# Eight gate sums moved beside the last tile of chunk attention, merge weights in six half-sized slots, and the last output rows issued by SyncE

**Profile.** The page is one execution under the profiler, slowest core; times in us unless marked ns, Lnnn a source line. Parts: engine busy times, 40 slices in busy tenths (PEclk is TensorE's granted clock), DMA queues, the critical chain, the costliest instruction groups (busy, mean ns, idle before and its releaser), DMA issues.

```text
span 3246.7 us, 55174 instructions; the slowest of 8 cores (3219.2 to 3246.7 us)
## 1 busy us (share of the span) xinstructions
PE 3061.8 (94%) x19099; PEld 1501.0 (46%) x19474; DVE 1363.0 (42%) x2357; ACT 1428.0 (44%) x1989; POOL 160.1 (5%) x313
## 2 busy tenths in 40 slices
PE   3999999999999999799999988899999999999997
PEld 1444444444444555455555544444444444444443
DVE  4224545325317777622333334533335324343312
ACT  3122424435215667778777866741232224223211
POOL 0000100001002000011111000000001000000101
PEclk9999999999999999999999999999999999999999
DMA  9979775544543111699989346427426623732312
GB/s 260 207 180 249 206 206 177 162 121 141 128 131 80 29 42 42 105 131 140 147 133 139 91 132 179 137 70 219 153 87 191 207 95 126 224 121 84 130 62 88
DMA packets 157243, 450.66 MB, mean 139 GB/s; under 512 B 16048, under 2 KB 48816, under 8 KB 143280
## 3 DMA queue, kind: packets, MB, share of 16 engines
q1 hardware_dynamic: 126752, 354.52, 38.1%
q0 software_dynamic: 30224, 92.59, 15.7%
HBM read 395.44 MB, written 126.35 MB: 161 GB/s over the span
## 4 chain that ended last, share of the span: by engine, by line
PE 84%; DMA 8%; issue 3%; ACT 2%; DVE 2%; SPq 0%; DVEq 0%; ACTq 0%; POOL 0%; POOLq 0%
PE pp L528 35%; PE pp L545 18%; PE pp L585 6%; PE pp L794 5%; PE pp L706 5%; PE pp L760 3%; PE pp L729 3%; PE pp L749 2%; DMA zT<-zs 2%; DMA side<-wbf 2%; PE pp L626 1%; DMA adaw<-wada 1%; ACT pbM L1056 1%; DMA oBT<-oBs 1%; DMA zin<-zT 1%
## 5 line engine op out<-in xcount | busy, mean ns | idle before, releaser
L528 PE MATMUL pp<-hT,ringb 128*128 128x512 bf16 x2758 | 622.7, 380 | 4.6 <-DVE oNm L1404 1.4
L1056 ACT ACTIVATE pbM<-pp 128x1024 bf16<-128x1024 f32 x512 | 518.0, 1024 | 185.2 <-PE pp L706 154.4
L528 PE MATMUL pp<-hT,ring 128*128 128x512 bf16 x2696 | 592.2, 379 | 2.8
L1153 DVE TENSOR_TENSOR act<-sg,pp 128x512 bf16<-128x512 f32 x352 | 241.6, 687 | 771.9 <-PE pp L528 609.8
L909 ACT ACTIVATE sg<-pp 128x512 f32<-128x512 f32 x352 | 208.3, 594 | 753.6 <-PE pp L528 736.0
L528 PEld LDWEIGHTS pp<-hT,ringb 128*128 128x128 bf16 x2816 | 276.0, 98 | 335.0 <-issue 4.6
L528 PEld LDWEIGHTS pp<-hT,ring 128*128 128x128 bf16 x2752 | 269.3, 98 | 324.7 <-issue 0.3
L545 PE MATMUL pp<-act,ring 128*128 128x512 bf16 x1380 | 306.3, 379 | 1.5
L545 PE MATMUL pp<-act,ringb 128*128 128x512 bf16 x1381 | 306.2, 379 | 1.4
L794 PE MATMUL pp<-h,wbig 128*128 128x512 bf16 x1003 | 292.6, 383 | 7.1 <-DVE zs L1380 5.6
L729 PEld LDWEIGHTS pp<-VE,pbM 128*128 128x128 bf16 x4224 | 204.5, 98 | 126.2 <-issue 10.8
(11 more groups left out here) (154 smaller groups left out, 2791.1 us busy)
## 6 DMA issues: line engine op xcount, KB each, us to landing
ringb<-wbf SPq DMA_DIRECT2D x44, 1024.0 KB, 5.2
adaw<-wada SPq DMA_DIRECT2D x72, 512.0 KB, 7.1
ring<-wbf SPq DMA_DIRECT2D x33, 1024.0 KB, 6.9
zT<-zs SPq DMA_DIRECT2D x128, 256.0 KB, 5.9
side<-wbf SPq DMA_DIRECT2D x64, 512.0 KB, 6.2
zin<-zT SPq DMA_DIRECT2D x64, 512.0 KB, 5.5
wbf<-wsrc POOLq DMA_DIRECT2D x92, 256.0 KB, 8.8
ringb<-wbf SPq DMA_DIRECT2D x32, 704.0 KB, 3.9
```

What stands on the lines that cost most here:

```text
L528: mm = e.matmul(bank(b + hf), lhsT=R[:, b0:b0 + 128], rhs=hrow(f, k, tl), start=k == 0, stop=k == 7)
L1056: e.activation(out=dst, in_=src[:, :], func=AF.Exp, scale=SCALE_MLA).then_inc(*s_exp.done(n))
L1153: e.tensor_tensor(out=actrow(f, j, tl), in0=half(sgt, s % 2), in1=bank(pair_at(f, p, s) + 1), op=ALU.mult).then_inc(*act_row.done((f, p, s)))
```

**Timings so far.**

| | before |
|---|---|
| time, undisturbed run | 3247.19 us |
| profiled execution, time | 3248.28 us |
| its span, core 4 (all cores 3219.2 to 3246.7) | 3246.7 us |
| mean granted TensorE clock, by core | 0.987 to 0.991 |
| PE busy | 3061.8 us, 94% |
| ACT busy | 1428.0 us, 44% |
| DVE busy | 1363.0 us, 42% |
| POOL busy | 160.1 us, 5% |
| chain of waits | PE 84%, DMA 8%, issue 3%, ACT 2%, DVE 2% |

**Computes.**

```python
x = x + 0.5 * g1 * swiglu(mod(rmsnorm(x, n1)), ffn1_w_in, ffn1_w_out)      # FFN 1, D_FF 2816
h = mod(rmsnorm(x, mix_norm))
z = h @ w_in          # MLA latents | chunk q, k, v | gate_a, gate_b (2 x 1024 columns)
y_a = mla_attention(z...) @ w_branch_a      # 8 heads, chunk-causal over all 4096 rows
y_b = chunk_attention(z...) @ w_branch_b    # 8 heads, own chunk of 64 and 8 chunks to the left
x = x + g2 * ((sigmoid(gate_a) * y_a + sigmoid(gate_b) * y_b) @ w_out)     # the merge
x = x + 0.5 * g3 * swiglu(mod(rmsnorm(x, n3)), ffn2_w_in, ffn2_w_out)      # FFN 2
out = rmsnorm(x, final_norm)
```

**Modification.**

1. The first eight gate sums (tile 0, columns 4 to 11) become jobs of the last chunk-attention tile. Their results leave by ScalarE (tanh) through two new slots, zc. The gate weights are loaded part by part, each as soon as the projection whose place it takes is done.
2. oB, the output of chunk attention on its way to HBM, has four slots instead of two.
3. Side weights have six slots of 1024 columns instead of three of 2048: twice as many loads of half the size.
4. Ahead of the merge, the first side loads and zin loads are spread over items n0 + 2 to n0 + 14 instead of all at n0 + 2.
5. The last eight output rows are stored by SyncE instead of GpSimd.

```diff
-        side, sg3 = [sb("side%d" % i, 2048, BF16) for i in range(3)], sb("sg3", 1024, F32)
+        side, sg3 = [sb("side%d" % i, 1024, BF16) for i in range(6)], sb("sg3", 1024, F32)
...
+        def oB_place(a):
+            return half(oBx if a % 4 > 1 else oBs, a % 2)
...
+        Z_JOBS = [("z", 0, c) for c in (*range(4, 12), *range(4), *range(12, 16))] + [
+            ("z", a, c) for a in range(1, 8) for c in range(16)]
+        Z_CHUNK = 8
...
-            longs = [(w, t + 1, i) for w, i in JOBS] if t + 1 < NT else []
+            longs = [(w, t + 1, i) for w, i in JOBS] if t + 1 < NT else Z_JOBS[:Z_CHUNK]
...
-                longs = [("z", c // 16, c % 16) for c in range(40 * i, 40 * (i + 1))]
+                longs = Z_JOBS[Z_CHUNK:][112 * i // 3:112 * (i + 1) // 3]
...
-            p, tl, q = v // 16, v // 8 % 2, v % 8
-            return (p, "B", tl, 4 * (q // 2) + 3) if q < 4 else (p, "O", tl, 2 * (q - 4) + 1)
+            p, tl, q = v // 32, v // 16 % 2, v % 16
+            return (p, "B", tl, 2 * (q // 2) + 1) if q < 8 else (p, "O", tl, q - 8)
...
-                    if a >= 2:
-                        e.wait_ge(*oB_out[a % 2].at(a - 2))
+                    if a >= 4:
+                        e.wait_ge(*oB_out[a % 4].at(a - 4))
...
+            def z_move(a, c):
+                key = ("z", a, c)
+                z = z_at[key]
+                e.wait_ge(*sproj.at(key))
+                if z < Z_CHUNK:
+                    out = half(zc, z % 2)
+                    if z >= 2:
+                        e.wait_ge(*zc_out[z % 2].at(z - 2))
+                else:
+                    out = half(zs, z % 3)
+                    if z >= Z_CHUNK + 3:
+                        e.wait_ge(*z_out[z % 3].at(z - 3))
+                e.activation(out=out, in_=held(z_tanh, key), func=AF.Tanh, scale=0.5).then_inc(*z_tanh.done(key))
...
-            e.wait_ge(*proj.at(("l", 7, 2)))
-            for g in range(4):
-                e.dma_start(out=wbig[:, g * 4096:(g + 1) * 4096], in_=wsrc[U_GATE + g]).then_inc(*gate_in.done(g))
+            for g, last in ((1, ("q", 7, 3)), (2, ("k", 7, 3)), (3, ("v", 7, 3)), (0, ("l", 7, 2))):
+                e.wait_ge(*proj.at(last))
+                e.dma_start(out=wbig[:, g * 4096:(g + 1) * 4096], in_=wsrc[U_GATE + g]).then_inc(*gate_in[g].done(g))
...
-                for a in range(16):
+                for a in range(8 if p == 3 else 16):
                     tl, k = a // 8, a % 8
                     e.wait_ge(*scale_row.at(("fin", p, tl, k)))
...
-                    side_load(0)
-                    side_load(1)
-                    z_load(0)
-                    side_load(2)
-                    for a in range(1, 4):
-                        z_load(a)
+                    for v in range(4):
+                        side_load(v)
+                if n == n0 + 5:
+                    side_load(4)
+                    side_load(5)
+                if n in (n0 + 6, n0 + 10, n0 + 12, n0 + 14):
+                    z_load((0, 1, 2, 3)[max(0, (n - n0 - 8) // 2)])
...
+            for k in range(8):
+                e.wait_ge(*scale_row.at(("fin", 3, 1, k)))
+                e.dma_start(out=outT[k * 128:(k + 1) * 128, 7 * 512:8 * 512],
+                            in_=xs(1, 3, k, 1)).then_inc(*last_out.done(k))
```

More of the change, by code:

```diff
@@ L130, in build_once @@
         raw, rsl, rot = sb("raw", 1536, F32), sb("rsl", 1024, F32), sb("rot", 1024, F32)
-        pad2c, sqb, pad2a, VEc = sb("pad2c", 1024, F32), sb("sqb", 1536, BF16), sb("pad2a", 1536, BF16), sb("VEc", 6336, BF16)
+        zc, sqb, oBx, pad2a = sb("zc", 1024, F32), sb("sqb", 1536, BF16), sb("oBx", 1024, BF16), sb("pad2a", 512, BF16)
+        VEc = sb("VEc", 6336, BF16)
         oNc, rcC = sb("oNc", 1024, BF16), sb("rcC", 8, F32)
@@ L178, in build_once @@
         pos_in, rot_out = [sig("pos_in%d" % i, 16) for i in range(2)], [sig("rot_out%d" % i, 16) for i in range(2)]
-        big_in, mla_in, gate_in, h2_in = sig("big_in", 16), sig("mla_in", 16), sig("gate_in", 16), [
+        big_in, mla_in, gate_in, h2_in = sig("big_in", 16), sig("mla_in", 16), [sig("gate_in%d" % i, 16) for i in range(4)], [
             sig("h2_in%d" % i, 16) for i in range(2)]
-        T_in, oB_out, oA_out, z_out = [sig("T_in%d" % i, 16) for i in range(2)], [sig("oB_out%d" % i, 16) for i in range(2)], [
+        T_in, oB_out, oA_out, z_out = [sig("T_in%d" % i, 16) for i in range(2)], [sig("oB_out%d" % i, 16) for i in range(4)], [
             sig("oA_out%d" % i, 16) for i in range(2)], [sig("z_out%d" % i, 16) for i in range(3)]
-        side_in, o_in, z_in, x1_in = [sig("side_in%d" % i, 16) for i in range(3)], sig("o_in", 16), [
+        zc_out = [sig("zc_out%d" % i, 16) for i in range(2)]
+        side_in, o_in, z_in, x1_in = [sig("side_in%d" % i, 16) for i in range(6)], sig("o_in", 16), [
             sig("z_in%d" % i, 16) for i in range(4)], [sig("x1_in%d" % k, 16) for k in range(8)]
+        last_out = sig("last_out", 16)
         out_out = [sig("out_out%d" % k, 16) for k in range(8)]
@@ L268, in blocks @@
             return buf.rearrange("p (a c) -> p a c", c=n)
+        Z_JOBS = [("z", 0, c) for c in (*range(4, 12), *range(4), *range(12, 16))] + [
+            ("z", a, c) for a in range(1, 8) for c in range(16)]
+        Z_CHUNK = 8
+        z_at = {job: z for z, job in enumerate(Z_JOBS)}
         JOBS = [("q", i) for i in range(4)] + [("k", i) for i in range(4)] + [("v", i) for i in range(4)] + [
             ("kpe", 0), ("l", 0), ("l", 1), ("l", 2)]
-        JOB_MM = {"q": 8, "k": 8, "v": 8, "kpe": 8, "l": 8, "sq": 2, "skv": 1, "K0": 1, "V0": 4, "T": 1}
+        JOB_MM = {"q": 8, "k": 8, "v": 8, "kpe": 8, "l": 8, "sq": 2, "skv": 1, "K0": 1, "V0": 4, "T": 1, "z": 8}
         def weave(n0, n1, longs, shorts, goal, size, fits, steps, done_at, order):
@@ L400, in side_unit @@
         def side_unit(p, tl, q):
-            return (p * 2 + tl) * 8 + q
+            return (p * 2 + tl) * 16 + q
         def side_last(v):
-            p, tl, q = v // 16, v // 8 % 2, v % 8
-            return (p, "B", tl, 4 * (q // 2) + 3) if q < 4 else (p, "O", tl, 2 * (q - 4) + 1)
+            p, tl, q = v // 32, v // 16 % 2, v % 16
+            return (p, "B", tl, 2 * (q // 2) + 1) if q < 8 else (p, "O", tl, q - 8)
         def step_at(f, p, s):
@@ L610, in c_mm, with z_mm @@
                         mm.then_inc(*proj.done(job))
+                elif w == "z":
+                    z_mm(t, i, k)
                 else:
                     c_t(t, i, inside)
+            def z_mm(a, c, k):
+                key = ("z", a, c)
+                if k == 0:
+                    if a == 0 and c % 4 == 0:
+                        e.wait_ge(*gate_in[c // 4].at(c // 4))
+                    if c == (4 if a == 0 else 0):
+                        e.wait_ge(*h2_in[a % 2].at(("gate", a)))
+                    acc[key] = two(z_done(a), key)
+                mm = e.matmul(acc[key], lhsT=wbig[:, c * 1024 + k * 128:c * 1024 + (k + 1) * 128],
+                              rhs=h2[:, (a % 2) * 4096 + k * 512:(a % 2) * 4096 + (k + 1) * 512], start=k == 0, stop=k == 7)
+                if k == 7:
+                    mm.then_inc(*sproj.done(key))
             def c_s(n):
@@ L735, in side_unit_in @@
                 v = side_unit(p, tl, q)
-                e.wait_ge(*side_in[v % 3].at(v))
-                return side[v % 3]
+                e.wait_ge(*side_in[v % 6].at(v))
+                return side[v % 6]
             def merge_mm(p, w, tl, m, k):
@@ L745, in merge_mm @@
                     if i == 0:
-                        acc[key] = side_unit_in(p, tl, 2 * (m // 4) + ab), two(mgp, (p, tl, m, ab))
+                        acc[key] = side_unit_in(p, tl, 2 * (m // 2) + ab), two(mgp, (p, tl, m, ab))
                     R, b = acc[key]
-                    b0 = ((m % 4) * 4 + i) * 128
+                    b0 = ((m % 2) * 4 + i) * 128
                     mm = e.matmul(b, lhsT=R[:, b0:b0 + 128], rhs=oin[:, ab * 2048 + i * 512:ab * 2048 + (i + 1) * 512],
@@ L756, in merge_mm @@
                     if k == 0:
-                        acc[key] = side_unit_in(p, tl, 4 + m // 2), two(x_mix, (p, tl, m))
+                        acc[key] = side_unit_in(p, tl, 8 + m), two(x_mix, (p, tl, m))
                     R, b = acc[key]
-                    b0 = ((m % 2) * 8 + k) * 128
-                    mm = e.matmul(b, lhsT=R[:, b0:b0 + 128], rhs=half(mg, k), start=k == 0, stop=k == 7)
+                    mm = e.matmul(b, lhsT=R[:, k * 128:(k + 1) * 128], rhs=half(mg, k), start=k == 0, stop=k == 7)
                     if k == 7:
@@ L787, in s_mm @@
                 elif w == "z":
[L788 to L798, removed]
+                    z_mm(a, c, k)
                 elif w == "K":
@@ L1013, in c_move @@
                             e.wait_ge(*h2_out[s].at(60 + s))
-                    e.activation(out=half(oBs, a % 2), in_=held(turn_c, (t, i)),
+                    e.activation(out=oB_place(a), in_=held(turn_c, (t, i)),
```

(71 more changed lines are left out.)

**Effect.** Faster: a run takes 0.89% less time than it did.

The changed kernel takes 3219.55 us (median), the kernel before 3256.87 us; the ratio is 0.9911, with a 95% interval of 0.9895 to 0.9927, so about 29 us less. (Both medians and their highest values, 3750.27 and 3770.25 us, hold runs in which a die ran at a lower clock; the ratio leaves them out.) The profiled executions: the slowest core's span fell from 3246.7 to 3217.8 us, the mean of the eight spans from 3232.4 to 3206.8 us.

What follows compares the result with a forecast made beforehand. TensorE's stream was taken to bound the kernel, at 94% of the span. Gains of 13 (gate sums), 17 (merge waits), 3 (clock) and 2 us (tail) summed to 35 us from 3247: 3212 us, range 3190 to 3240.

Steps and rivals of the forecast that it cites:

- four terms: Whole kernel: 13 us gate sums, 17 us merge waits, 3 us clock, 2 us tail, together 35 us less.
- the two largest terms: 17 us from waits removed in the merge, and 13 us from gate sums moved out of the MLA stage.
- The gate sums: MLA stage to last chunk tile: 64 matmuls, 13.9 us, go where TensorE idles 13.2 us; 13 us come back.
- That step: Last chunk tile: stays at 37 us, as eight tanh (some 5 us) cancel against the 5.9 us stop taken away.
- ScalarE's stop before oBs: Last chunk tile: ScalarE stood 5.9 us, oBs' halves landing in a full DMA queue; four oB slots take it away.
- The merge: Side-weight waits of 15.8 and 2.9 us and 5.6 us for zs go; 17 of 24.3 us counted, plus 3 for clock.
- the next in line: Merge: ScalarE's exp comes next once the waits go, so only 17 of 24.3 us are counted.
- The tail: Last rows: eight issues on GpSimd take 5.18 us and start late; on SyncE an estimated 2 us less.
- The way to slower that I named: zc's stores: ScalarE waits three times some 10 us (+30), MLA stage gives nothing back; about 3256 us.

**Why the prediction was right, and what of it was off.**

The forecast was 3212 us and a gain of 35 us, as the sum of four terms; measured were 3219.55 us and about 29 us. The direction, the order of the terms and that TensorE's stream sets the time were right; the two largest terms were mis-sized, both upwards. On the mean of eight cores the edited stretches gave 27.4 us.

The main cause of the gain, in two parts. TensorE no longer waits for side weights (the merge's weights) nor, ahead of the merge, for zs (the slots that hold gate sums until they are stored): 14.1 us over the last MLA group and FFN 2. And 64 matmuls, 13.9 us at 0.217 us each, left the MLA groups for the last chunk tile, in which TensorE idled: 11.3 us over tile and groups, of which 2.6 us stay when the sums are moved back, by the cure of a stop of ScalarE in that tile.

- **The gate sums: 13 us forecast, 11.3 us measured, by a different path.** I said that 64 matmuls of 0.217 us leave the MLA stage and that the last chunk tile stays as long as it was, since eight tanh, some 5 us of ScalarE, would cancel against ScalarE's cured stop of 5.9 us before oBs. The stage gave back more, 16.1 us, but the tile grew by 4.8 us. That step failed: the cured stop gave back 4.1 us, and the sums cost the tile 8.9 us, not 5. The first tanh stood between the Ln of the two latent norms, so that the changes from Ln to tanh, back, and to tanh again brought three table loads of 1.28 us, which the forecast had not counted, into a stretch in which ScalarE had no gap. With a plain copy in place of the tanh the tile took 42.3 us instead of 45.5, so the loads are 3.2 us of the 8.9. The Trainium skill, page "ScalarE: Activation LUTs", section "What ACT_TABLE_LOAD costs", states about 1283 ns for the load and about 1380 ns of drain on top for each switch. The trace agrees on the load (1.28 us), and shows none of the drain: the operation before it ended at 1323.13, the tanh began at 1324.44 us.
- **The main cause on the attention's side is the work moved out of the stage that TensorE fills.** With the sums alone moved back, TensorE's work in the three MLA groups was 526.1 us against 511.4 us on the mean core, the groups took 17.6 us more and the tile 8.9 us less. So moving the sums is worth 8.7 us net; with the groups differing by up to 6.7 us between executions of the same code, the size is rough, the direction is not (569.4 to 575.0 us for tile and groups in five kernels with the sums in the tile, 583.5 and 585.3 us in two without). That the groups gained from the early gate loads falls: those loads were still early in that run, and its groups took 546.9 us against 545.4 us before the change.
- **ScalarE's stop before oBs (the slots of chunk attention's output), forecast to cancel against the tanh:** it had cost the tile 4.1 us (40.7 us before, 36.6 us with the sums moved back). It goes with either of two edits: with the gate loads early, two oB slots gave a tile of 46.0 us and four 45.5; with the gate loads late again, the sums moved back and four slots kept, the tile took 36.7 us.
- **The merge: 17 + 3 us forecast, 14.1 us measured** (6.1 in the head of the last MLA group, its 16 items ahead of the merge; 5.6 in the merge; 2.4 in FFN 2, where the same code differs by up to 2.8 us). That the waits for side weights vanish was right, 16.1 us to none on the mean core. How much of it comes back was under-sized: the waits for zin (gate values, gated in place), mg (the gated rows) and oin (attention outputs loaded from HBM) rose from 11.1 to 21.7 us. I had named ScalarE's exp as the next in line; its waits did not grow. Next were the merge's own loads and the gating behind them. With three large side slots, and all first loads of the merge issued in one burst again, the kernel was 12.4 us slower over these stretches on the mean core; with only the burst put back and six small slots it was 1.5 us slower, so the six slots alone showed as 10.9 us.
- **Spreading the first loads over the items is nearly neutral.** With six slots and the burst TensorE stopped 6.1 us in the head; spreading the loads ended that stop and shortened the head from 34.6 to 26.3 us. But the merge then reached data that had not landed (VectorE's waits for zin's loads there were 2.0 us with the burst and 2.9 to 7.0 us in the five kernels with spread loads), and 3 to 7 of these 8.3 us went back.
- **The tail: 2 us forecast, 2.0 us measured.** From the last matmul of FFN 2 to the end 18.5 us became 16.5 us (16.4 to 16.6 us in all seven kernels whose last rows SyncE issues); no run put this edit alone back.
- **The way to slower that I named,** ScalarE held by the two slots of zc (where the moved sums wait for their store), 30 us on top and nothing back from the MLA stage: it did not come, as the stores landed in 2.1 us once the gate loads were spread. (Its sum set 21 us of merge and tail against it, where the forecast's own terms, 17 + 3 + 2, are 22.) It was near, though: with ScalarE made quicker by the plain copy, it waited 0.7 to 4.6 us for such a store.

What stays open: in the last group's merge zin has four slots, and its loads land late all the same; whether that is their place in the queue, among side and x1 loads, was not run alone. In FFN 2, where zin has two slots, it is open whether the slots or the queue make the gating late.

**What to carry to other kernels.**

Work moved out of a stage that one engine fills came back here in full (14.7 us of matmuls, 17.6 us of time), but ask of the stage that takes it up which other engine it loads, and in what order: here the filler's tanh around an Ln cost ScalarE three table loads. When a wait is taken away, read which load or slot is next before counting its microseconds: the waits for side weights, 14.9 us with three slots, were worth 10.9 us with six, and spreading loads to free one store made others late. Two cures for the same stop (more slots, a less crowded queue) don't add up.

**What the runs showed of the hardware.**

The same store of 128 KB landed in 1.8 to 2.0 us beside four casting loads of 1024 KB that were issued apart (9.0 us each to land), and in 7.4 to 13.9 us beside the same four issued together (26.8 us each). A stop of TensorE cost more than itself. The head of the last group had 25.9 us of work in 26.3 us, at a granted clock of 1.00, where nothing stopped it. With the burst put back it took 34.6 us on the mean core with a stop of 6.1 us, and TensorE's busy time for the same matmuls was 28.1 us: 2.2 us of the 8.3 are no wait, but slower work. Core 2 shows it, before and after its stop of 8.69 us:

```profile
1907.33 1.03 PE L635 MATMUL pp<-h,wbig 128*128 128x512 bf16 x4
...
1917.72 1.86 PE L635 MATMUL pp<-h,wbig 128*128 128x512 bf16 x4 [8.69 <-DVE zs L1406]
...
1920.67 1.07 PE L635 MATMUL pp<-h,wbig 128*128 128x512 bf16 x4
```

The four matmuls behind the stop ran at the lower of the clock's two levels (1.2 instead of 2.4 GHz), the next four of that kind (1.07 us) again near the upper one; the granted clock was 0.62 over the 8 us from 1912 to 1920. The last chunk tile shows the clock too: with the sums beside it, on core 3, the granted clock was 1.00, without them, on core 5, 0.86.
